# One-hot products for the first Q rows and V order, x loads paced by landing, and more buffers in the opening of a hybrid attention step

**Profile.** The page is one execution under the profiler, slowest core; times in us unless marked ns, Lnnn a source line. Parts: engine busy times, 40 slices in busy tenths (PEclk is TensorE's granted clock), DMA queues, the critical chain, the costliest instruction groups (busy, mean ns, idle before and its releaser), DMA issues.

```text
span 1001.1 us, 24992 instructions; the slowest of 8 cores (987.8 to 1001.1 us)
## 1 busy us (share of the span) xinstructions
PE 799.4 (80%) x8694; PEld 474.7 (47%) x8788; DVE 625.2 (62%) x1282; ACT 607.5 (61%) x989; POOL 50.9 (5%) x78
## 2 busy tenths in 40 slices
PE   2779678859779779688788898998999877858764
PEld 1556445635537546456465464454444433424322
DVE  0234245766575766577756466558776777787686
ACT  1446247647557657367676777867675556546652
POOL 1000000101010011010000000000000000000000
PEclk9899789979989979889999999999999999979988
DMA  9977833677783586757374143726352455552443
GB/s 161 188 160 155 166 91 73 97 152 115 166 150 71 126 143 126 185 86 126 93 176 131 41 103 62 231 86 166 125 185 84 136 146 146 156 149 77 141 149 128
DMA packets 139510, 131.25 MB, mean 131 GB/s; under 512 B 63244, under 2 KB 119836, under 8 KB 137468
## 3 DMA queue, kind: packets, MB, share of 16 engines
q1 hardware_dynamic: 108764, 104.78, 36.8%
q0 software_dynamic: 30624, 24.88, 19.2%
HBM read 115.74 MB, written 37.83 MB: 153 GB/s over the span
## 4 chain that ended last, share of the span: by engine, by line
PE 49%; DMA 13%; DVE 12%; issue 12%; ACT 10%; SPq 3%; DVEq 1%; ACTq 0%; POOL 0%; POOLq 0%
PE ps L889 16%; PE ps L901 11%; PE ps L896 8%; PE scores L925 4%; PE ps L959 4%; DMA t_v<-arena 4%; DMA pkva<-arena 3%; PE ps L973 3%; ACT arena L1108 2%; DMA arena<-ca 2%; DMA arena<-wA 2%; DVE arena L1502 2%; DMA t_q<-arena 1%; DVE arena L1415 1%; DVE arena L1456 1%
## 5 line engine op out<-in xcount | busy, mean ns | idle before, releaser
L889 PE MATMUL ps<-xT_sb,arena 128*128 128x512 bf16 x957 | 249.3, 408 | 58.7 <-DMA xT_sb<-xT 21.1
L1108 ACT ACTIVATE arena<-scores 128x1024 bf16<-128x1024 f32 (+1 forms) x236 | 237.6, 1016 | 41.1 <-PE scores L925 40.0
L1415 DVE TENSOR_TENSOR arena<-arena 128x1024 bf16<-128x1024 bf16 (+1 forms) x236 | 159.8, 682 | 83.1 <-ACT arena L1108 81.7
L889 PEld LDWEIGHTS ps<-xT_sb,arena 128*128 128x128 bf16 x1024 | 98.3, 103 | 173.8 <-issue 87.7
L901 PE MATMUL ps<-arena,xT_sb 128*128 128x128 bf16 x2560 | 164.0, 225 | 12.0 <-DMA arena<-wA 3.4
L901 PEld LDWEIGHTS ps<-arena,xT_sb 128*128 128x128 bf16 x2560 | 151.9, 101 | 24.4 <-issue 21.9
L896 PE MATMUL ps<-arena 128*128 128x512 bf16 x485 | 118.2, 392 | 33.6 <-DVE arena L1474 20.2
L925 PE MATMUL scores<-arena 64*128 64x128 bf16 (+1 forms) x1616 | 109.9, 252 | 16.9 <-DMA arena<-arena 9.2
L959 PE MATMUL ps<-arena 128*64 128x128 bf16 (+1 forms) x1616 | 100.2, 241 | 16.7 <-DVE arena L1415 12.3
L1097 ACT COPY arena<-ps 128x512 f32<-128x512 f32 x64 | 37.5, 586 | 124.2 <-PE ps L889 120.2
L973 PE MATMUL ps<-arena 128*64 128x256 bf16 (+2 forms) x904 | 93.8, 284 | 7.4 <-DVE arena L1432 2.8
(11 more groups left out here) (144 smaller groups left out, 821.4 us busy)
## 6 DMA issues: line engine op xcount, KB each, us to landing
arena<-ca SPq DMA_DIRECT2D x48, 256.0 KB, 6.1
arena<-x SPq DMA_DIRECT2D x21, 512.0 KB, 5.3
y<-arena SPq DMA_DIRECT2D x21, 512.0 KB, 3.1
arena<-c_CS SPq DMA_DIRECT2D x16, 512.0 KB, 6.5
xT_sb<-xT POOLq DMA_DIRECT2D x8, 1024.0 KB, 11.4
pkva<-arena SPq DMA_DIRECT2D x32, 256.0 KB, 3.9
arena<-t_v SPq DMA_DIRECT2D x15, 512.0 KB, 5.6
arena<-ca POOLq DMA_DIRECT2D x48, 128.0 KB, 7.1
```

The source lines that it names most:

```text
L889: mm = e.matmul(bank[:, :], lhsT=w[:, kc, c:c + 128], rhs=rhs, start=(kc == 0), stop=(kc == 7))
L1108: e.activation(out=pT[i % 3][:, :, lo:], in_=scores[i % 2][:, :, lo:], func=AF.Exp, scale=0.125).then_inc(m_ex.sem, 1)
L1415: e.tensor_tensor(out=p, in0=p, in1=m, op=ALU.mult).then_inc(m_mk.sem, 1)
```

**Timings so far.**

| what | value |
|---|---|
| time, median of 3 runs | 1005.21 us (1002.53 to 1005.66) |
| profiled execution | 1002.6 us, span of its slowest core 1001.1 us |
| spans of the 8 cores | 987.8 to 1001.1 us |
| TensorE (PE) busy | 799.4 us, 80% of the span |
| VectorE (DVE), ScalarE (ACT) busy | 625.2 us (62%), 607.5 us (61%) |
| chain that ended last | PE 49%, DMA 13%, DVE 12%, issue 12%, ACT 10% |
| DMA bytes | 131.25 MB, mean 131 GB/s |

**Reference program.**

```python
def layer(x, w_in, sinks, w_o, ln_g, ln_b):          # 1024 features; x (4096, 1024) on each core
    h = x @ w_in
    qa, ka, va, ga, qb, kb, vb, gb = split(h)        # A: 8 heads of 64; B: 8 query, 2 KV heads of 64
    qa, ka, qb, kb = rope(...)                       # rotates the first 16 of each head's 64 columns
    # mixer A: three banded attentions (128 keys back) over positions strided by 1, 4 and 16
    parts = [band_partial(dilate(qa, d), dilate(ka, d), dilate(va, d)) for d in (1, 4, 16)]
    oa = merge(parts)                                # weighted by their softmax denominators
    ob = merge([band_partial(qb, kb, vb)], sink)     # mixer B, stride 1, a sink for each head
    mix = concat(oa * silu(ga), ob * silu(gb))
    y = layer_norm(ALPHA * x + mix @ w_o) * ln_g + ln_b
    return y, last 2048 rows of K|V of A, last 128 of B
```

**Modification.**

`QN` and `VN` are new units for tiles 0 to 3 of the first pair. QN makes Q's rows with two products against constant 0/1 matrices, one that keeps the unrotated rows of the tile `spq` and one that puts the rotated rows of `rot` in their places. VN makes V1 from V4 with 16 products of 128 columns against shifted 0/1 matrices. The DMA copies of those rows, and V1's read from `t_v` for these tiles, are gone; the store of V to `t_v` stays for V16. Each x tile's load is issued when the tile two before it has landed. There are three rotary tables (`cs`) in place of two, four `spq` in place of two, and two `kvoK`. The units of tiles 4 to 7 stand in another order over steps 6 to 15 (before: 7 to 15). Semaphore declarations and counts that follow from this are cut here.

```diff
--- before.py
+++ after.py
@@ -44,6 +44,14 @@
     c["CS"] = np.ascontiguousarray(tab.reshape(128, 2, 8, 512).transpose(2, 0, 1, 3).reshape(8, 128, 1024))
     c["ktab"] = np.ascontiguousarray(np.stack([cos.reshape(8, 128, 32), sin.reshape(8, 128, 32)], axis=2).reshape(8, 128, 64))
     c["eye"] = np.eye(128, dtype=np.float32)
+    c["vsel"] = (np.arange(516)[None, :] == 4 * k + 4).astype(np.float32)
+    plain, turned = np.eye(128, dtype=np.float32), np.zeros((128, 128), np.float32)
+    for h in range(2):
+        plain[64 * h:64 * h + 16] = 0
+        for x in range(2):
+            for f in range(8):
+                turned[64 * x + 8 * h + f, 64 * h + 8 * x + f] = 1
+    c["qsel"] = np.concatenate([plain, turned], axis=1)
     angs = (np.float32(PAST) * inv).astype(np.float32)
     c["cs_s"] = np.repeat(np.concatenate([np.cos(angs), np.sin(angs)])[None, :].astype(np.float32), NS, 0)
     c["i16"] = np.eye(16, dtype=np.float32)
@@ -135,7 +143,7 @@
             fill.setdefault(lo + n * (hi - lo) // len(units), []).append(u)
 
     def tile(T):
-        return [(k, 0, T, 0) for k in ("RQ", "K", "V", "Q", "KT")]
+        return [(k, 0, T, 0) for k in ("RQ", "K", "V", "Q", "KT", "QN", "VN")]
 
 
     lead = tile(0) + tile(1)
@@ -147,10 +155,9 @@
         add_set(_d16_groups(0, r), kind="F16", j=0, H=0, r=r, T=r)
         gates.append((len(steps) - 1, ("G", 0, r, 1)))
     spread(tile(2), 0, 3)
-    spread(tile(3), 3, 7)
-    spread(tile(4), 7, 11)
-    spread([(k, 0, T, 0) for k, T in (("RQ", 5), ("V", 5), ("RQ", 6), ("V", 6), ("RQ", 7), ("V", 7), ("Q", 5), ("K", 5), ("Q", 6), ("K", 6),
-                                      ("KT", 5), ("Q", 7), ("K", 7), ("KT", 6))], 11, 16)
+    spread(tile(3), 3, 6)
+    spread([(k, 0, T, 0) for k, T in (("RQ", 4), ("V", 4), ("K", 4), ("Q", 4), ("RQ", 5), ("KT", 4), ("V", 5), ("K", 5), ("Q", 5), ("RQ", 6),
+                                      ("KT", 5), ("V", 6), ("K", 6), ("Q", 6), ("RQ", 7), ("KT", 6), ("Q", 7), ("V", 7), ("K", 7))], 6, 16)
     unit(16, "KT", 0, 7, 0)
     unit(6, "SHR", 0, 0, 0)
     for j in range(4):
@@ -322,6 +329,8 @@
         return ap
 
     mixT = [place(4096 * i, [128, 4, 512], BF16) for i in range(2)]
+    vsel = place(0, [128, 516], BF16)
+    qsel = place(1032, [128, 2, 128], BF16)
     mst = [place(8192 + 1024 * i, [128, 512], BF16) for i in range(3)]
     QT = place(32768, [128, S], BF16)
     KT = place(40960, [128, S], BF16)
@@ -341,7 +350,7 @@
     maskD = place(125440, [128, 384], BF16)
     hrot = {"A": place(126208, [128, 128], F32)}
     kvoV = [place(o, [128, 512], F32) for o in (128000, 144928)]
-    kvoK = place(130048, [128, 512], F32)
+    kvoK = [place(o, [128, 512], F32) for o in (130048, 2048)]
     ktmp = [place(132096 + 256 * i, [128, 4, 2, 8], F32) for i in range(4)]
     ktab = [place(133120 + 256 * i, [128, 2, 4, 8], F32) for i in range(2)]
     eye = place(133632, [128, 128], BF16)
@@ -350,11 +359,11 @@
     esink = place(144512, [128, 4], F32)
     ostat = [place(144544 + 72 * i, [128, 18], F32) for i in range(5)]
 
-    cs = [place(14336 + 4096 * i, [128, 2, 512], F32) for i in range(2)]
+    cs = [place(o, [128, 2, 512], F32) for o in (14336, 18432, 24576)]
     rc = place(22528, [128, 512], F32)
     kx = [place(11264 + 512 * i, [128, 4, 2, 16], F32) for i in range(2)]
     rb = place(28672, [128, 512], F32)
-    spq = [place(30720 + 1024 * i, [128, 512], BF16) for i in range(2)]
+    spq = [place(o, [128, 512], BF16) for o in (30720, 31744, 4096, 5120)]
     rbB = place(144928, [128, 512], F32)
 
     QTB = [place(o, [128, 4, 512], BF16) for o in (32768, 24576, 36864)]
@@ -846,6 +853,27 @@
                           skip_group_check=True)
         mm.then_inc(m_un.sem, 1)
 
+    def pe_reorder(e, u, seen):
+
+        T = u[2]
+        if "sel" not in seen:
+            seen.add("sel")
+            e.wait_ge(m_sel.sem, 32)
+        if u[0] == "QN":
+            e.wait_ge(m_ea.sem, m_ea.at[("Q", 0, T, 0)])
+            e.wait_ge(m_ed.sem, m_ed.at[(("RQ", 0, T, 0), 2)])
+            bank = pe_bank(e, u)
+            e.matmul(bank[:, :], lhsT=qsel[:, 0], rhs=spq[T][:, :], start=True, stop=False)
+            mm = e.matmul(bank[:, :], lhsT=qsel[:, 1], rhs=rot[rbuf[("RQ", 0, T, 0)]][:, :], start=False, stop=True)
+        else:
+            e.wait_ge(m_ea.sem, m_ea.at[("V", 0, T, 0)])
+            bank = pe_bank(e, u)
+            for b in range(4):
+                for r in range(4):
+                    mm = e.matmul(bank[:, b * 128:(b + 1) * 128], lhsT=vsel[:, 128 * b + 4 - r:128 * b + 132 - r], rhs=V4[:, 4 * T + r, :],
+                                  start=(r == 0), stop=(r == 3))
+        mm.then_inc(m_un.sem, 1)
+
     def pe_unit(e, u, seen):
         kind, j, T, x = u
         if kind in ("SH", "SHR", "SHB", "SN", "SNB", "SP", "SPB"):
@@ -912,7 +943,7 @@
         elif st["kind"] == "acc":
             if ("rows", "acc", st["T"]) not in seen:
                 seen.add(("rows", "acc", st["T"]))
-                e.wait_ge(m_rows0[st["T"]].sem, 64)
+                e.wait_ge(m_ea.sem, m_ea.at[("QN", 0, st["T"], 0)])
                 e.wait_ge(m_ea.sem, m_ea.at[("KT", 0, st["T"], 0)])
         elif st["kind"] != "F16" and ("rows", st["j"], st["H"]) not in seen:
             seen.add(("rows", st["j"], st["H"]))
@@ -934,7 +965,7 @@
         elif st["kind"] == "acc":
             if ("v", "acc", st["T"]) not in seen:
                 seen.add(("v", "acc", st["T"]))
-                e.wait_ge(m_v0[st["T"]].sem, 16)
+                e.wait_ge(m_ea.sem, m_ea.at[("VN", 0, st["T"], 0)])
         else:
             key = (st["j"], st["H"])
             if ("v", key) not in seen:
@@ -1010,22 +1041,23 @@
         if kind == "Q":
             if j:
                 e.wait_ge(m_sc.sem, m_sc.at[last_step[(False, j - 1, T // 4)]])
+            out = QT[:, T * 512:(T + 1) * 512] if j or T > 3 else spq[T][:, :]
+            e.copy(out=out, in_=bank[:, :]).then_inc(m_ea.sem, 1)
+        elif kind == "QN":
             e.copy(out=QT[:, T * 512:(T + 1) * 512], in_=bank[:, :]).then_inc(m_ea.sem, 1)
-            if j == 0 and T < 4:
-                if T >= 2:
-                    e.wait_ge(m_q3.sem, m_q3.at[(0, T - 1)])
-                e.copy(out=spq[T % 2][:, :], in_=bank[:, :]).then_inc(m_ea.sem, 1)
+        elif kind == "VN":
+            e.copy(out=V1[:, 4 * T:4 * T + 4, :].rearrange("p b c -> p (b c)"), in_=bank[:, :]).then_inc(m_ea.sem, 1)
         elif kind in ("K", "BK"):
             n = KU.index(u)
             if (kind, T) == ("BK", 7):
                 e.wait_ge(m_un.sem, m_un.at[("BG", 3, 4, 0)])
                 e.copy(out=kvoK7, in_=bank[:, :]).then_inc(m_ea.sem, 1)
             elif out_k(u):
-                if m_ko.at[u] > 16:
-                    e.wait_ge(m_ko.sem, m_ko.at[u] - 16)
-                    last = [w for w in KU[:n] if w[2] >= 4][-1]
-                    e.wait_ge(m_ed.sem, m_ed.at[(last, 6)])
-                e.copy(out=kvoK[:, :], in_=bank[:, :]).then_inc(m_ea.sem, 1)
+                x = KLONG.index(u)
+                if x >= 2:
+                    e.wait_ge(m_ko[x % 2].sem, m_ko[x % 2].at[u] - 16)
+                    e.wait_ge(m_ed.sem, m_ed.at[(KLONG[x - 2], 6)])
+                e.copy(out=kvoK[x % 2][:, :], in_=bank[:, :]).then_inc(m_ea.sem, 1)
             else:
                 if n >= 2:
                     e.wait_ge(m_ed.sem, m_ed.at[(KU[n - 2], 3)])
@@ -1211,7 +1243,7 @@
             if n >= 2:
                 e.wait_ge(m_rst[n % 2].sem, m_rst[n % 2].at[u] - 16)
                 if not isb and T - 2 < 4:
-                    e.wait_ge(m_rows0[T - 2].sem, 64)
+                    e.wait_ge(m_un.sem, m_un.at[("QN", 0, T - 2, 0)])
             if (kind, T) == ("RBQ", 0):
                 e.wait_ge(m_un.sem, m_un.at[LASTSP])
             e.wait_ge(m_ed.sem, at[(u, 1)])
@@ -1555,21 +1587,19 @@
     def pool_main(e):
         e.dma_start(out=wR, in_=d_wR.rearrange("p (k f) -> p k f", k=8)).then_inc(m_wR.sem, 16)
         for t in range(8):
-            if t == 2:
-                e.wait_ge(m_un.sem, m_un.at[("V", 0, 0, 0)])
-            elif t == 3:
-                e.wait_ge(m_un.sem, m_un.at[("Q", 0, 1, 0)])
-            elif t >= 4:
-                e.wait_ge(m_un.sem, m_un.at[("RQ", 0, t - 2, 0)])
+            if t >= 2:
+                e.wait_ge(m_xT[t - 2].sem, 16)
             e.dma_start(out=xT[:, t], in_=d_xT[t].rearrange("p (k f) -> p k f", k=8)).then_inc(m_xT[t].sem, 16)
             if t == 0:
                 e.dma_start(out=wA[0], in_=d_wA[0].rearrange("p (k f) -> p k f", k=8)).then_inc(m_wA[0].sem, 16)
                 e.dma_start(out=eye, in_=dc["eye"][:, :]).then_inc(m_eye.sem, 16)
+                e.dma_start(out=qsel.rearrange("p s c -> p (s c)"), in_=dc["qsel"][:, :]).then_inc(m_sel.sem, 16)
+                e.dma_start(out=vsel, in_=dc["vsel"][:, :]).then_inc(m_sel.sem, 16)
             if t == 1:
```

(63 more changed lines are left out.)

**Forecast.** TensorE has most to do in the first 150 us, yet idles about 28 us. Of 20.0 us of waits 15 won, minus 5.5 us of products, plus 3 us of clock: 1005.2 less 12.5 is about 992.5 us, range 984 to 1002.

**Effect.** The kernel now needs 1.3% less time.

The changed kernel took 994.04 us (median of 4 runs, 991.8 to 994.74) against 1005.43 us for the kernel before: 11.4 us less, ratio 0.9874, with an interval of 0.984 to 0.9908. Its profiled execution has cores of 976.2 to 991.8 us. An execution can be slow, with the clock of one die lower; here the ratios and their intervals leave such executions out, while the medians in microseconds have all of them.

The account below looks back on a forecast made before the run.

Parts of the forecast that it names:

- making Q's rows and V's order by one-hot products on TensorE saves more than it costs: First 150 us: 9.2 us of waits for rotated Q row copies go, 5.5 us of QN and VN products come.
- 12.57 us store of V: On the chain in the opening: V rows' store to HBM, 12.57 us, named among what goes.
- TensorE's 5.3 us wait for ScalarE's copy at L1041: First 150 us: 5.3 us for ScalarE's copy of V, waiting for an output buffer that slow stores hold.
- the whole gain is made in the first 150 us and all behind them only shifts: Whole kernel: the change acts on the first 150 us, gains 12.5 us there, and all that follows only shifts.
- all three waits that were counted: First 150 us: row copies 9.2 us, x tile 5.5 us, V copy 5.3 us; 15 of 20.0 us taken as won.
- loading x by landing wins the 5.5 us wait for x: Opening: x tiles no longer wait for TensorE's units, so the second wait for an x tile, 5.5 us, goes.
- its strongest way to be slower than before: Opening: x tiles and second weights saturate DMA, delaying table loads and V stores; 1010 us, chance of slower 0.08.
- fewer gaps bring back clock: Around 100 us: TensorE with fewer gaps is granted more clock than 0.73, an estimated 3 us.

**Why the prediction was right in its number and wrong in its route.**

The forecast was 992.5 us, 12.5 us less, from shorter waits in the first 150 us; measured were 994.04 us, 11.4 us less. That the two are so close is luck: at 150 us the changed kernel led by 5.9 us only, for a loss that the sum left out had eaten the rest, and gains behind the opening, which the sum left out too, made up for it.

The main cause of the measured gain is the second f32 buffer for K rows. Put into the kernel before by itself it took the ratio to 0.9868, as much as the whole change (0.9874); taken out of the changed kernel it left 0.9959. With one buffer ScalarE waited 18.0 us in three places for the buffer's store to the output, and with two for none in the kernel that had only this part (1.0 us in the changed one). The other parts nearly cancel: the one-hot products made the kernel 0.36% faster alone, the new order of the units about 1% faster where each x tile is loaded after a unit of TensorE, and loading each x tile when the tile two before it has landed made it 1.21% slower.

- That making Q's rows and V's order by one-hot products on TensorE saves more than it costs: right. 9.2 us of waits for row copies less 5.5 us of products is 3.7 us; this part alone measured 3.6 us, with an interval of 0.8 to 6.3 us. The near match is partly chance: the wait for the K buffer, which isn't in that sum, grew from 5.2 to 9.5 us. The products of one tile take 1.49 us in the changed kernel's chain (0.38 + 0.22 + 0.89), 6.0 us for four tiles. The 12.57 us store of V that the prediction named beside them stays in the changed kernel, and no term of its sum used it.
- That TensorE's 5.3 us wait for ScalarE's copy at L1041 was the copy of V waiting for an output buffer: the wait was real and went away, the buffer was misnamed. L1041 copies the transposed K. It stood behind L1028, the copy of K into its single buffer, which waited 5.2 us for the store. The wait's line in a table names the instruction that came last, and the timeline one line higher names the cause. Read so, the same row would have led to the other two waits of L1028, 7.3 us near 255 us and 5.5 us near 400 us, well behind the opening.
- That the whole gain is made in the first 150 us and all behind them only shifts: this is the step that failed. At attention step 20 of 236 (150 us) the changed kernel led by 5.9 us, not 12.5, and at step 103 (424 us) by 12.2 us (median of the cores). With only the second K buffer put into the kernel before, the lead grew from 6.0 to 14.5 us in the same stretch. The buffer serves every head pair, and it was priced only in the opening. In the opening itself all three waits that were counted went away, 20.0 us where 15 were taken as won, but new ones came, of 7.9 us for the K table above all.
- That loading x by landing wins the 5.5 us wait for x: the wait went away, but the new order of the units alone does that, and the landing cost more than the wait. With each x tile loaded after a unit of TensorE again and all else changed, the wait stayed away and the ratio went from 0.9874 to 0.9753, about 12 us; with the old order of units too, a wait of 5.8 us for x was back. With that way of loading, two 1 MB loads are in flight for as long as x tiles are left; from 50 to 100 us rotary tables then took 29.7 us to land in place of 8.8, the 32 KB K table 26.1 in place of 8.9, and TensorE waited 7.9 us behind the K table. The prediction named this as its strongest way to be slower than before, 1010 us, and kept it out of the sum; it did happen and cost about 12 us, which the gains outside the sum, of the K buffer and of the new order, made up for. With landing kept but one load in flight the ratio was 0.9767.
- That fewer gaps bring back clock: right in direction. From 25 to 150 us the granted clock was 0.93 where it had been 0.86 (the mean as a share of the 2.4 GHz level, the other level being 1.2 GHz), and from 100 to 125 us 1.00 where it had been 0.73. But from 75 to 100 us, with the 7.9 us wait, it was 0.80 where it had been 0.93. How much of the 3 us that were put down for it came wasn't separated.

Why the tables were so late is shown in part. From 50 to 100 us the DMA engines were busy 0.94 with x loaded by landing and 0.93 with each x tile loaded after a unit of TensorE, so they were nearly full in both. SyncE's queue, which carries the tables, fell behind ahead of that: from 25 to 50 us it moved 1.09 MB by landing and 1.88 MB after units, and GpSimd's queue, which carries x, 3.41 and 2.62 MB. From 50 to 92 us SyncE's moved 2.81 and 3.07 MB, and GpSimd's 5.28 and 4.55 MB. The K table that held TensorE was issued at 53.55 us and landed at 91.93 us, 0.7 us after the last of GpSimd's large loads (issued at 77.0 us, 14.2 us to landing). The Trainium skill (DMA: Bandwidth & Descriptors, "Queues, rings and completion order") states that each DMA engine takes turns between the queues that have work for it, a packet at a time. Whether that is what held the tables back, the trace doesn't settle: from 50 to 92 us it counts 739 packets of GpSimd's queue (7.1 KB each) and 2023 of SyncE's (1.4 KB each), which aren't turns one for one. No run here changed the packets alone.

**What to carry to other kernels.**

Price each part of a change over the whole program, and follow a wait to the buffer that ends it: a one-buffer stage costs wherever its line runs, and here one small part of the change, 2 KB more of buffer in each partition, had as much as the whole. When loads are brought forward, ask what shares the DMA engines and is needed sooner. While small tables must get through, keep one bulk load in flight or pace the loads by the work that uses them; here either made the kernel over 1% faster than two in flight. A forecast that meets the measured time has not shown its reasons by that.

**What was not expected of the hardware.**

At attention step 37 of 236 (near 195 us) the changed kernel loses 5 us of its lead to something that no semaphore in the trace explains. On the timeline TensorE stops within one group of eight products, after two of them, and goes on 6.6 us later:

```profile
190.78 0.25 PE L990 MATMUL ps<-arena 128*64 128x128 bf16 x2
...
197.58 0.53 PE L990 MATMUL ps<-arena 128*64 128x128 bf16 x6 [6.56 <-issue]
```

All 8 cores have this gap, 4.4 to 6.6 us long. With the same TensorE program and one K buffer, or with each x tile loaded after a unit of TensorE, no core has it at L990 (with x loaded after units four cores have one of 1.4 to 4.2 us at the transpose of K, near 240 us); with one x load in flight seven cores have it at L990 again, 1.1 to 6.0 us. So it hangs on timing and not on the program alone.

The DMA records of the same trace show what ends it. The queue that the profile calls "instruction" moves 16 KB at a time. None of its loads stands between 176.7 and 195.0 us, and then there is this one (packets, MB, share of the engines from 195.0 to 196.1 us):

```profile
q8 instruction: 1, 0.02, 5.2%
```

TensorE goes on 1.6 us after its end. In the traces of all eight kernels TensorE has 33 gaps of over 0.7 us that no semaphore explains, and each ends 1.2 to 1.6 us after the end of such a 16 KB load. In the changed kernel this load starts 4.0 to 6.0 us after the exponential of step 36; with one K buffer and the same TensorE program it starts 1.2 to 3.7 us ahead of it, and there is no gap. So the traces point to a late load of instructions as what TensorE waits for here. No run changed that load alone, and why it starts late isn't shown.

Most of the 5 us doesn't last. The lead is 6.1 us at step 36, 0.8 us at step 37 and 3.7 us at step 46. Right behind this place the kernel with one K buffer waits 1.7 to 5.7 us on every core for a load of the sample tokens' cache, and the changed kernel doesn't. So the gap explains the dip in the lead, and by step 46 some 2.4 us of lead are still missing.
